# Before the first expert: routing, sorting and the memory keys in a new order

**Trace summary.** One profiled execution on the slowest core, in us unless ns is written; L12 is line 12 of the kernel. 1 busy time (PEld: TensorE's weight loads), 2 busy tenths in 40 slices (PEclk: granted clock), 3 DMA queues, 4 the chain that ended last, 5 costly groups with the idle time before them and its releaser, 6 DMA issues.

```text
span 3087.9 us, 42763 instructions
## 1 busy us (share of the span) xinstructions
PE 2977.5 (96%) x17641; PEld 2501.4 (81%) x17641; DVE 2220.7 (72%) x3431; ACT 1530.9 (50%) x1777; POOL 59.6 (2%) x93
## 2 busy tenths in 40 slices
PE   8899999999999998999999999999999799999997
PEld 7786999999888876699999888887546578888885
DVE  3845698775776667399777576666832699999997
ACT  3321445665445431144566444443121478888885
POOL 0000000000000000010000000000000000000000
PEclk9897999999999999999999999999999899999999
DMA  6003465777978743266677887862333399999995
GB/s 259 28 1 121 149 242 206 264 263 284 375 287 287 272 167 123 109 219 227 232 251 269 328 338 282 293 243 82 110 135 136 116 360 400 392 398 397 395 393 231
DMA packets 113649, 746.07 MB, mean 242 GB/s; under 512 B 9216, under 2 KB 44336, under 8 KB 50736
## 3 DMA queue, kind: packets, MB, share of 16 engines
q1 hardware_dynamic: 98432, 641.79, 56.1%
q10 hardware_dynamic: 7840, 72.11, 5.6%
q0 software_dynamic: 7184, 29.45, 2.4%
HBM read 655.23 MB, written 88.08 MB: 241 GB/s over the span
## 4 chain that ended last, share of the span: by engine, by line
PE 86%; DVE 8%; DMA 3%; ACT 2%; issue 1%; ACTq 0%; SPq 0%; POOL 0%; POOLq 0%; DVEq 0%
PE ps L1481 21%; PE ps L1482 21%; PE ps L1483 21%; PE ps L406 8%; PE ps L391 3%; PE ps L1562 2%; PE ps L399 2%; PE ps L734 1%; PE ps L2773 1%; DMA rowS<-in_rows_dram 1%; DMA gate_table<-arena 1%; DVE rounded L1732 1%; DMA arena<-hidden_table 1%; DVE ring_rounded L1732 1%; PE ps L2966 0%
## 5 line engine op out<-in xcount | busy, mean ns | idle before, releaser
L1481 PE MATMUL ps<-rounded 128*128 128x256 f32 (+1 forms) x2208 | 746.0, 338 | 10.5 <-DVE rounded L1732 5.9
L1482 PE MATMUL ps<-rounded 128*128 128x256 f32 (+1 forms) x2144 | 717.8, 335 | 0.0
L1483 PE MATMUL ps<-rounded 128*128 128x512 f32 (+1 forms) x2112 | 715.1, 339 | 0.0
L3106 DVE TENSOR_TENSOR rounded<-ring,rounded 128x1024 fp32r<-128x1024 f32 x420 | 486.6, 1220 | 25.8 <-ACT rounded L3024 23.7
L1481 PEld LDWEIGHTS ps<-rounded 128*128 128x128 f32 x2208 | 420.6, 190 | 54.8 <-issue 11.6
L1482 PEld LDWEIGHTS ps<-rounded 128*128 128x128 f32 x2144 | 408.7, 191 | 39.9
L1483 PEld LDWEIGHTS ps<-rounded 128*128 128x128 f32 x2112 | 402.8, 191 | 43.0
L3024 ACT CAST rounded<-ring 128x1024 fp32r<-128x1024 f32 x420 | 408.9, 1048 | 8.0 <-PE ps L1483 5.6
L1851 DVE TENSOR_TENSOR rounded<-ring,rounded 128x1024 fp32r<-128x1024 f32 x256 | 313.7, 1226 | 83.3 <-ACT rounded L1670 83.1
L1670 ACT CAST rounded<-ring 128x1024 fp32r<-128x1024 f32 x256 | 268.3, 1049 | 145.4 <-PE ps L1483 128.9
L1483 PE MATMUL ps<-rounded,ring_rounded 128*128 128x256 f32 x1120 | 316.1, 282 | 0.0
(11 more groups left out here) (608 smaller groups left out, 4495.7 us busy)
## 6 DMA issues: line engine op xcount, KB each, us to landing
ring<-in_peer_dram SPq DMA_DIRECT2D x256, 1024.0 KB, 5.5
ring<-in_moe_dram SPq DMA_DIRECT2D x105, 2048.0 KB, 11.5
ring<-in_wfix_dram SPq DMA_DIRECT2D x38, 2048.0 KB, 8.0
hidden_table<-ring ACTq DMA_DIRECT2D x32, 1024.0 KB, 4.1
gate_table<-arena ACTq DMA_DIRECT2D x16, 2048.0 KB, 11.3
arena<-gate_table SPq DMA_DIRECT2D x32, 1024.0 KB, 8.3
arena<-hidden_table SPq DMA_DIRECT2D x32, 1024.0 KB, 10.6
expert_rows<-lnrow POOLq DMA_DIRECT2D x34, 512.0 KB, 6.8
```

The costliest lines, as they stand in the source:

```text
L1481: pe.matmul(dst, lh, rh, start=start, stop=False, **kw)
L1482: pe.matmul(dst, lh, rl_, start=False, stop=False, **kw)
L1483: return pe.matmul(dst, ll, rh, start=False, stop=stop, **kw)
L3106: dve.tensor_tensor(w_lo[m % NUNIT], unit_raw(m), w_hi[m % NUNIT].bitcast(F32), ALU.subtract)\
```

**Starting point.**

| | us |
|---|---|
| median of 3 timed executions | 3089.16 |
| lowest, highest | 3085.98, 3090.27 |
| profiled execution: its span (the page gives no other time for it) | 3087.9 |
| busy TensorE | 2977.5 (96%) |
| busy VectorE | 2220.7 (72%) |
| busy ScalarE | 1530.9 (50%) |
| chain that ended last: TensorE, VectorE, DMA | 86%, 8%, 3% of the span |

**Task.**

```python
h = rms_norm(x, norm_xa_g)
x = x + memory_cross_attention(h, rms_norm(mem, norm_mem_g), xa_w_q, xa_w_k, xa_w_v, xa_w_o)
t = rms_norm(x, norm_ffn_g)
# hierarchical_moe
group_probs = softmax(t @ w_group + b_group)
g_p, g_idx = top_k(group_probs, 1)
e_logits = (t @ w_expert + b_expert).reshape(n, 4, 8)
in_group = take_along_axis(e_logits, g_idx[:, :, None], axis=1)[:, 0]
e_p, e_idx = top_k(softmax(in_group), 2)
weights = g_p * e_p / sum(e_p)
for e in range(32):
    hid = silu(t @ w_gate[e]) * (t @ w_up[e])
    y = y + combine[:, e:e+1] * (hid @ w_down[e])
x = x + y
return rms_norm(x, final_norm_g)
```

**Change tried.**

- The load of the memory keys and values waits for the merge of the second mixer (steps `oh` and `oh_ev`), no longer for the finished query rows.
- TensorE turns the unscaled rows `xtok` for the router; the scale 1/rms of each token multiplies the logits afterwards. The scaled rows `xn` and their `hi` and `lo` parts are made tile by tile.
- The first four weight units are split ahead of the last residual sum; constants of the sort are made during attention.
- A running sum of the choices (`chosen_upto`) goes through TensorE, so that the places stand in PSUM; the sort matrix is announced in two halves, and the sort uses five banks in place of six.
- The first expert reads `xs_hi` and `xs_lo` directly; the copy of the second expert's window doesn't wait for it. Tables are made after the evictions of the sort.

```diff
@@ load_memory_kv
-        pool.wait_ge(S("x_ready"), 5)
+        pool.wait_ge(S("second_tensor"), M2_PE["oh"])
+        pool.wait_ge(S("second_vector"), M2_DVE["oh_ev"])
+        pool.wait_ge(S("second_scalar"), M2_ACT["oh_ev"])
...
@@ xa_tensor
-                    pe_turn_tile(pe, xn, "xft", 0)
+                    pe_turn_tile(pe, xtok, "xft", 0)
...
@@ xa_scalar
-        for tt in range(TT):
+        split_hi(act, 0)
+        split_hi(act, 1)
+        act.wait_ge(S("xv_mm"), 4)
+        split_hi(act, 2)
+        split_hi(act, 3)
+        for tt in range(TT):
+            act_take_tile(act, "xft", tt)
             std_on_scalar(act, f"nf.{tt}", lnst7[:, tt, 14:15])
-            act_take_tile(act, "xft", tt)
+            act.wait_ge(S("xn_rows"), tt + 1)
+            act.copy(xn_hi[:, tt, :], xn[:, tt, :]).then_inc(S("xn_hi"), 1)
...
@@ xa_vector
+        for m in range(4):
+            split_lo(dve, m)
+        for tt in range(TT):
+            row, tmp = xtok[:, tt, :], lnst7[:, tt, :]
             add_to_x(dve, S("xo_mm"), tt, (4 + tt, 6 + tt))
-            link(dve_tile_rms(dve, f"nf.{tt}", xtok[:, tt, :], lnst7[:, tt, :], xn[:, tt, :]))
             dve.sem_inc(S("z_ready"), 1)
+            dve.bn_stats(tmp[:, 0:6], row[:, 0:512])
+            dve.bn_stats(tmp[:, 6:12], row[:, 512:1024]).then_inc(S("row_moments"), 1)
             dve_take_tile(dve, "xft", tt)
...
+            dve.tensor_scalar(xn[:, tt, :], row, tmp[:, 15:16], None, ALU.mult).then_inc(S("xn_rows"), 1)
+            if tt == 0:
+                rows_lo(dve, 0)
...
+    place = ps[:, 4:6, 0:32]
+    SORT_BANKS = (1, 3, 6, 7, 0, 1, 3, 6)
...
@@ moe_tensor
+        pe.matmul(ps[:, 4, 0:32], before_me, both[:, 0, :], start=True, stop=False)
+        pe.matmul(ps[:, 5, 0:32], before_me, both[:, 1, :], start=True, stop=False)
+        pe.matmul(ps[:, 5, 0:32], K("ones"), both[:, 0, :], start=False, stop=False)
+        pe.wait_ge(S("rt_picked"), 2)
+        pe.matmul(ps[:, 4, 0:32], K("ones"), chosen_upto[:, 0:32], start=False, stop=True)
+        pe.matmul(ps[:, 5, 0:32], K("ones"), chosen_upto[:, 0:32], start=False, stop=True).then_inc(S("rt_mm"), 1)
...
+        for k in range(2, KD):
+            if k >= 5:
+                pe.wait_ge(S("xs_lo"), k - 4)
+            sort(k, 0)
+            sort(k, 1)
...
+                    if b == 0:
+                        pe.wait_ge(S("xs_lo"), max(5, k + 1))
+                    x_parts = (xs_hi[:, k, 0:WINDOW], xs_lo[:, k, 0:WINDOW]) if b == 0 else (x_hi_b[:, k, :], x_lo_b[:, k, :])
...
@@ moe_scalar, moe_vector: window_hi, window_lo
-            if b > 0:
+            if b > 1:
                 act.wait_ge(S("mo_used"), first_done(b - 1))
...
@@ moe_vector
-        link(dve.tensor_tensor(rl, bank(4, 2, 64)[:, :, 0:36], over(rowS[:, 1152:1188], 1, TT), ALU.add))
+        for tt in range(TT):
+            last = dve.scalar_tensor_tensor(rl[:, tt, :], ps[:, 4, 64 * tt:64 * tt + 36], lnst7[:, tt, 15:16],
+                                            rowS[:, 1152:1188], ALU.mult, ALU.add)
...
+        link(dve.tensor_tensor(late[:, 0, :], both[:, 0, :], both[:, 1, :], ALU.add))
+        dve.tensor_tensor_scan(chosen_upto[:, 1:33], ones32, late[:, 0, :], 0.0, ALU.mult, ALU.add).then_inc(S("rt_picked"), 1)
+        rows_lo(dve, 1)
...
-        link(dve.tensor_tensor(place, rank, over(before, 1, TT), ALU.add))
...
+        for k in range(KD):
+            dve.wait_ge(S("xs_hi"), k + 1)
+            dve.scalar_tensor_tensor(xs_lo[:, k, 0:2 * T], bank(SORT_BANKS[k]), col("g_ffn", k),
+                                     xs_hi[:, k, 0:2 * T].bitcast(F32), ALU.mult, ALU.subtract).then_inc(S("xs_lo"), 1)
+        for m in range(4, 8):
+            split_lo(dve, m)
+        dve.tensor_copy(tab[:, 0:32], before)
...
-        window_lo(0)
-        for m in range(4, 8):
-            split_lo(m)
+        window_lo(1)
```

More of the change, by code:

```diff
@@ L2827, in take_values @@
             dve.tensor_copy(oxT[:, 2 * h:2 * h + 2, :], bank(h, 2, T)).then_inc(S("xo_in"), 1)
+        for c in range(4):
+            dve.tensor_scalar(iota512[:, c * P:(c + 1) * P], K("iota"), float(c * P), None, ALU.add)
+        dve.tensor_scalar(before_me, K("causal")[:, 0:P], -1.0, 1.0, ALU.mult, ALU.add)
+        link(dve.tensor_scalar(chosen_upto[:, 0:1], K("iota")[:, 0:1], 0.0, None, ALU.mult))
         maxima(0)
@@ L2839, in xa_vector @@
             take_values(h)
+        for m in range(4):
+            split_lo(dve, m)
         for tt in range(TT):
+            row, tmp = xtok[:, tt, :], lnst7[:, tt, :]
             add_to_x(dve, S("xo_mm"), tt, (4 + tt, 6 + tt))
-            link(dve_tile_rms(dve, f"nf.{tt}", xtok[:, tt, :], lnst7[:, tt, :], xn[:, tt, :]))
             dve.sem_inc(S("z_ready"), 1)
+            dve.bn_stats(tmp[:, 0:6], row[:, 0:512])
+            dve.bn_stats(tmp[:, 6:12], row[:, 512:1024]).then_inc(S("row_moments"), 1)
             dve_take_tile(dve, "xft", tt)
+            dve.wait_ge(S("row_moments"), tt + 1)
+            link(dve.bn_aggr(tmp[:, 12:14], tmp[:, 0:12]))
+            link(dve.tensor_scalar(tmp[:, 14:15], tmp[:, 12:13], tmp[:, 12:13], tmp[:, 13:14], ALU.mult, ALU.add))
+            dve.tensor_scalar(tmp[:, 14:15], tmp[:, 14:15], RMS_EPS, None, ALU.add).then_inc(S("variance"), 1)
+            dve.wait_ge(S("deviation"), NORM[f"nf.{tt}"])
+            link(dve.reciprocal(tmp[:, 15:16], tmp[:, 14:15]))
+            dve.tensor_scalar(xn[:, tt, :], row, tmp[:, 15:16], None, ALU.mult).then_inc(S("xn_rows"), 1)
+            if tt == 0:
+                rows_lo(dve, 0)
         dve.sem_inc(S("x_ready"), 1)
@@ L2920, in down_done, with split_hi, split_lo, rows_lo @@
         return UNIT_NO["down", b, 3] + 1
+    def split_hi(act, m):
+        kind, b, i = UNITS[m]
+        if i == 0:
+            act.wait_ge(*moe_full(kind, b))
+        if m >= NUNIT:
+            act.wait_ge(S("mo_used"), m - NUNIT + 1)
+        act.copy(w_hi[m % NUNIT], unit_raw(m)).then_inc(S("mo_hi"), 1)
+    def split_lo(dve, m):
+        dve.wait_ge(S("mo_hi"), m + 1)
+        dve.tensor_tensor(w_lo[m % NUNIT], unit_raw(m), w_hi[m % NUNIT].bitcast(F32), ALU.subtract)\
+           .then_inc(S("mo_lo"), 1)
+    def rows_lo(dve, tt):
+        dve.wait_ge(S("xn_hi"), tt + 1)
+        dve.tensor_tensor(xn_lo[:, tt, :], xn[:, tt, :], xn_hi[:, tt, :].bitcast(F32), ALU.subtract).then_inc(S("xn_lo"), 1)
     def moe_tensor(pe):
@@ L2933, in moe_tensor @@
         pe.wait_ge(S("rt_picked"), 1)
[L2934 to L2940, removed]
@@ L2941, in moe_tensor @@
-        pe.wait_ge(S("to_sorted"), 1)
[L2942 to L2946, removed]
-                for tt in range(TT):
-                    last = pe.matmul(bank(b), part[:, tt, k * P:(k + 1) * P], to_sorted[:, tt, :],
-                                     start=(n == 0 and tt == 0), stop=(n == 1 and tt == 1))
-            last.then_inc(S("xs_mm"), 1)
+        pe.matmul(ps[:, 4, 0:32], before_me, both[:, 0, :], start=True, stop=False)
@@ new lines, in moe_tensor @@
+        pe.matmul(ps[:, 5, 0:32], before_me, both[:, 1, :], start=True, stop=False)
[3 more added lines that the diff above has]
+        pe.matmul(ps[:, 5, 0:32], K("ones"), chosen_upto[:, 0:32], start=False, stop=True).then_inc(S("rt_mm"), 1)
+        pe.matmul(ps[:, 2, 0:32], K("ones"), both[:, 0, :], start=True, stop=False)
@@ new lines, in moe_tensor, with sort @@
+        pe.matmul(ps[:, 2, 0:32], K("ones"), both[:, 1, :], start=False, stop=True).then_inc(S("rt_mm"), 1)
+        def sort(k, tt):
+            for n, part in enumerate((xn_hi, xn_lo)):
+                last = pe.matmul(bank(SORT_BANKS[k]), part[:, tt, k * P:(k + 1) * P], to_sorted[:, tt, :],
+                                 start=(n == 0 and tt == 0), stop=(n == 1 and tt == 1))
+            if tt == 1:
+                last.then_inc(S("xs_mm"), 1)
+        pe.wait_ge(S("xn_lo"), 2)
+        pe.wait_ge(S("to_sorted"), 1)
@@ L2952, in hidden @@
+        sort(0, 0)
+        sort(1, 0)
+        pe.wait_ge(S("to_sorted"), 2)
+        sort(0, 1)
+        sort(1, 1)
+        for k in range(2, KD):
[3 more added lines that the diff above has]
+            sort(k, 1)
         def hidden(b, i):
@@ L2958, in hidden @@
                     k, c = 2 * i + j, slice(512 * j, 512 * j + 512)
-                    last = three_passes(pe, bank(2 * n + b % 2), (x_hi_b[:, k, :], x_lo_b[:, k, :]),
+                    if b == 0:
+                        pe.wait_ge(S("xs_lo"), max(5, k + 1))
+                    x_parts = (xs_hi[:, k, 0:WINDOW], xs_lo[:, k, 0:WINDOW]) if b == 0 else (x_hi_b[:, k, :], x_lo_b[:, k, :])
+                    last = three_passes(pe, bank(2 * n + b % 2), x_parts,
                                         (w_hi[m % NUNIT][:, c], w_lo[m % NUNIT][:, c]), k == 0, k == KD - 1)
@@ L2983, in turn_last_places @@
         def turn_last_places():
-            pe.wait_ge(S("rt_picked"), 2)
+            pe.wait_ge(S("rt_picked"), 3)
             for tt in range(TT):
@@ L2999, in moe_tensor @@
```

(81 more changed lines are left out.)

22 lines of the change are left out of this document (8 added, 14 removed).

**After the run.** The kernel now needs 0.63% less time.

The changed kernel takes 3068.07 us (median of 4; 3067.19 to 3069.41), the kernel before 3087.57 us (median of 4 that ran beside it; 3084.88 to 3090.27). The ratio is 0.9937, 95% interval 0.9926 to 0.9949: about 19.5 us faster, and within 0.6 us of the 3,067.5 us forecast. The forecast had been a gain of 21.7 us from 3089.16 us.

The account below looks back on a forecast made before the run. TensorE was taken to bound the kernel from the experts on. Gains of 7 (memory keys), 15 (second expert's splits earlier) and 1 us (fewer stalls) make 23 us, less 1.5 us for small waits: 3,067.5 us, range 3,061 to 3,076 us.

Parts of the forecast that it names:

- Saturated experts pass a gain on whole: From the experts on, TensorE is busy 100.00 of 100.00 us, so an earlier start should reach the end almost whole.
- Memory keys, 7 us: Logits of line 2729 wait 7.7 us for the memory keys; loading these at the merge, some 60 us earlier, saves 7 us.
- Unscaled rows take the normalisation off the path: Last residual sum to routing: turning unscaled rows, with a 2.29 us subtraction also off the path, starts routing near 2418, not 2421.79.
- Places on TensorE, about 1 us: Routing to sort: summing places on TensorE saves four short VectorE steps, about 1 us; sort near 2427, not 2432.60.
- First expert reads sorted rows, second window early: First two experts: no window copied for the first, near 2437.5; second's splits near 2449.5, 15 us earlier than 2464.61.
- A further 1 us from fewer stalls: The next two experts: fewer stalls there add perhaps 1 us of gain.
- The lower clock as the way to a slower kernel: Sort and first two experts: some 150 matmuls about 0.2 us longer, costing 30 us, about 3,097 us; chance of slower 0.02.
- The sum: Whole kernel: 7 + 15 + 1 = 23 us gained, less 1.5 us for small waits, giving 3,067.5 us.

**Why the prediction was right, step by step.**

The main cause: TensorE needs 17.24 us for a block of the experts in both kernels and waits for nothing in the steady stretch (from the sixth block's turn of its hidden rows to the copy of the last but one expert's rows both take 494.55 us), so the end moves by the time that TensorE stands idle, or runs at its lower clock, ahead of it. The change took away 22.6 us of that between the last products of the merge and that copy: 5.7 us up to the residual sum, 11.35 us from there to the first expert (36.32 to 24.97 us), 5.6 us in the first experts. Some 7 of the 22.6 us are products that no longer run at the lower clock (1.8 us behind the keys, 1.65 in the router, some 3.5 in the first experts), a gain that the forecast didn't count. The timed medians moved by 19.5 us (3087.57 to 3068.07 us; 16 to 23 us by the interval of the ratio).

- **Saturated experts pass a gain on whole.** Right. With the 6.6 us of weights and rows of the choices cut into pieces and the tables made early, TensorE had no wait left between the first expert and the last but one, and the stretch from the residual sum fell by a further 8.13 us, the 2.2 + 4.2 us of waits plus about 1.7 us of slow products that had been expected of it.
- **Memory keys, 7 us.** The mechanism was right, the size was not. The row read as a wait of 7.7 us adds TensorE's two queues, products and weight loads; the engine waited 3.76 us. What saved the term is something the forecast left out: the forty products behind the wait ran partly at the lower clock and took 10.79 us against 8.96. Together the stretch got 5.7 us shorter. With the late load put back alone the stretch up to the residual sum grew by 6.34 us, and the granted clock just behind the wait was 0.50.
- **Unscaled rows take the normalisation off the path.** Right, and worth more than forecast, in part by luck. Routing was expected 8.15 us after the residual sum and came after 6.34; before it was 11.94. With scaled rows put back alone the stretch from the residual sum grew by 5.59 us, 4.45 of them ahead of the first expert. Of this the router's products make up 1.65 us: 3.60 us before and with scaled rows, 1.95 us now, at the higher clock. The forecast had no such term, and it doesn't follow from the unscaled rows alone: with the memory keys late and the rows unscaled they took 3.60 us as well.
- **Places on TensorE, about 1 us.** Right in direction. Putting them back on VectorE cost 1.67 us, splitting the first four units late again 1.90 us. VectorE's queue to the sort accounts for a part: the sort started 1.10 and 1.34 us later, the first expert 0.61 and 0.76. Most of the rest are products at the lower clock behind waits in the first blocks, of which it isn't shown that these edits cause them.
- **First expert reads sorted rows, second window early.** Right. On a kernel with early tables both together were worth 10.0 us, the direct read some 6.5 and the early window some 3.5 us, if late weights far behind the edits (3.4 and 1.9 us) are left out. The forecast put the start of the second expert's splits at 2464.61 us, but that row opens with the second of eight units. TensorE took that unit 16.29 us earlier than before, counted from the residual sum; 15 us were forecast for the splits.
- **A further 1 us from fewer stalls.** Right in sign, for another reason. Of the 16.92 us that reached the end 16.29 were there at that unit, so the blocks behind it gave about 0.6 us. The stalls didn't shrink: 6.6 us of short VectorE steps hold up the splits, and TensorE waits 4.2 us in the third block where it waited 3.6 us before. Fewer products ran slow behind the wait, seven in place of thirteen. The forecast read the steady stretch and not these blocks. The order of the change costs here too: its tables come after the evictions, and moving them ahead shortened the stretch by 1.53 us.
- **The lower clock as the way to a slower kernel.** It did not come: the granted clock is 0.76 in the sort's first 10 us and 1.00 through the first expert (2,430 to 2,441 us). The clock helped instead: before, the first expert began with twelve products at 0.43 us (granted clock 0.50). With the slow products of the third block that is some 3.5 of the 5.6 us gained in the first experts; 1.4 us are shorter waits. No run shows why the first expert starts at the higher clock now.
- **The sum.** 23 us less 1.5 us for small waits. The stretches give 22.6, the medians 19.5, so the terms were 0.4 us off in all because their errors cancelled: keys 1.3 us too large, the rest 0.9 us too small. The time came out within 0.6 us by luck as well: the kernel before measured 1.6 us less beside the changed one than the 3089.16 us that the forecast started from.

The parts undone one by one add up to 5.59 + 1.90 + 1.67 + 10.0 - 1.53 = 17.6 us against the 16.9 us measured from the residual sum on, each with a trace of its own and slow products that differ by up to 2.9 us; so the sum agrees no better than that. The announcement of the sort matrix in two halves was not tried alone.

**What to carry to other kernels.**

Where an engine is saturated to the end of the kernel, count the idle time and the slow products of the engine that saturates, ahead of it and in its first blocks; earlier loads or splits count only as far as they shorten those. An idle row that gives two times may add two queues of one engine: look at the waits of the engine itself. Side work on an engine with little to spare goes in pieces smaller than what it has to spare in a block; in one lump it stalled TensorE behind the second block and behind the thirteenth alike, for 4.2 and 3.6 us.

**What the runs showed of the hardware.**

Behind a wait TensorE can run at the lower of its two levels (1.2 GHz against 2.4 GHz): 1.8 us of slow products behind 3.76 us for the keys, and 1.6 us behind 4.2 us in the third block (5.81 us came back when the stall was removed), with products of 512 columns at 0.43 us in place of 0.23. The length of the wait alone doesn't set how many run slow. Behind the wait in the third block, 3.6 to 4.3 us long, it was none in the kernel whose second window waits (the granted clock stayed at 1.00), seven or eight in four kernels, thirteen or fourteen in four others, up to 2.9 us; no run shows what decides it. At the higher level such products start 0.227 us apart in the first expert and 0.233 us in the later blocks.

The Trainium skill, "TensorE: Matmul & The Clock Gate", section "Part 1: The HAM clock gate", gives 426.7 ns from start to start of back-to-back products at the lower clock and 215.7 ns at the higher one for 512 columns. The trace agrees on the first (0.43 us) and not on the second (0.227 to 0.233 us at a granted clock of 1.00).

Unchanged work ahead of the change reached the same instruction up to 7 us apart from trace to trace, while stretch 1 behind it repeated within 0.1 us. For parts of a kernel worth 2 us such a stretch tells more than five timed runs do, as long as slow products and late loads in it are looked for first: from the sixth turn to the end of stretch 2 nine of the twelve kernels took 494.4 to 494.8 us, two took 3.4 and 1.9 us more because weights came late, and one has its lump of side work there.
